# Own norm by TensorE from squares of x_own, slots interleaved from the third own tile, separate raw and low weights, four rotated-key buffers

### Which function is being tuned?

```python
n = rmsnorm(x, g_attn)                     # fp32, 1024 prompt tokens and 8 x 16 sample tokens, D = 1024
qa, ka, va, qb, kb, vb = split(n @ w_in)   # rope on qa, ka, qb, kb
h = x + concat([swa_with_sinks(qa, ka, va), rmsnorm(diff_attn(qb, kb, vb), g_subln) * (1 - lam_init)]) @ w_out
h = h + cross_attn(rmsnorm(h, g_cross), *mem_kv(mem, g_mem, w_xkv), w_xq) @ w_xo
h = h + square(relu(rmsnorm(h, g_mlp) @ w_up)) @ w_down
y = rmsnorm(h, g_final)

def rmsnorm(x, g):
    return x * rsqrt(mean(x * x, axis=-1) + EPS) * g
```

### Which lines change?

The own norm no longer comes from rows of x (`x_rows` 0 and `x_tail`, loaded and squared on ScalarE with an accumulated sum); ScalarE squares `x_own`, which is loaded anyway, into `x_sq`, and TensorE sums over the partitions (new step `so`). The list of steps starts slots behind the second own tile and puts own tiles 4 and 5 behind both slots 3. Units 0, 1, 7 and 8 have their raw form in buffers 9 and 6, and their low parts go to `both_lo`, which overwrites nothing. `slot_k` has four buffers. Keys are turned one long step later instead of two or three. The loads come in another order, and the turns of the attention are spread.

```diff
@@ -86,56 +86,67 @@
                 later(3, "vt", u)
 
 
+    def slot_out(u, n):
+        add("slot_out", u, n)
+        later(1, "kt", u, n)
+
     def slot(u, n):
         big("slot", u, n)
-        if u < U_VB:
-            add("slot_out", u, n)
-            later(KEYS_LATER, "kt", u, n)
+        slot_out(u, n)
 
     def both_slots(n):
         add("slot", 0, n)
         big("slot", 1, n)
+        if n + 2 <= SLOTS:
+            add("x_slot", n + 2)
         for u in range(2):
             add("slot_out", u, n)
-            later(2, "kt", u, n)
+            later(1, "kt", u, n)
 
     add("setup")
+    add("so")
+    add("sum_own")
     add("x_own")
     add("hi", 0, 0); add("hi", 0, 1)
+    add("diag", "own")
     own(0)
-    add("sum_own")
+    add("rb", "own", 0)
+    add("lo", 0, 0); add("lo", 0, 1)
+    add("x_slot", 1)
     own(1)
-    add("diag", "own")
-    add("x_slot", 1)
-    add("lo", 0, 0); add("lo", 0, 1)
+    add("hi", 1, 0)
+    big("slot", 0, 1)
+    add("hi", 1, 1)
+    add("lo", 1, 0)
     own(2)
-    add("hi", 1, 0); add("hi", 1, 1)
+    add("x_slot", 2)
+    add("lo", 1, 1)
     own(3)
-    add("rb", "own", 0)
     add("x_sum", 1)
-    add("x_slot", 2)
-    own(4)
-    add("lo", 1, 0); add("lo", 1, 1)
+    big("slot", 1, 1)
+    add("x_slot", 3)
+    slot_out(0, 1)
     add("x_sum", 2)
-    own(5)
-    slot(0, 1)
-    add("hi", 2, 0); add("hi", 2, 1)
-    slot(0, 2)
-    add("lo", 2, 0); add("lo", 2, 1)
-    add("x_slot", 3); add("x_sum", 3)
-    slot(1, 1)
+    big("slot", 0, 2)
+    slot_out(1, 1)
+    slot_out(0, 2)
     slot(1, 2)
     add("consts")
-    add("x_slot", 4); add("x_sum", 4)
+    add("x_slot", 4)
+    add("x_sum", 3)
+    both_slots(3)
+    own(4)
+    add("hi", 2, 0); add("hi", 2, 1)
+    own(5)
+    add("lo", 2, 0); add("lo", 2, 1)
+    add("x_sum", 4)
+    both_slots(4)
     slot(U_KVA, 1)
-    both_slots(3)
-    add("x_slot", 5)
-    for n in range(4, SLOTS + 1):
+    add("x_sum", 5)
+    for n in range(5, SLOTS + 1):
         if n < SLOTS:
             add("x_sum", n + 1)
         both_slots(n)
-        if n + 2 <= SLOTS:
-            add("x_slot", n + 2)
     for t in range(2 * U_QA, 2 * U_VB):
         own(t)
...
@@ -183,13 +194,17 @@
     f()
     for hd in range(NH):
         score_pair(diff_step(hd, 0))
+        if hd == 1:
+            turn(1)
+        elif hd == 2:
+            turn(diff_step(0, 1))
         f()
         add("comb", diff_step(hd, 1))
         if hd == 0:
-            turn(0); turn(1)
+            turn(0)
         elif hd == 1:
             add("AVswa", 0); add("AVswa", 1)
-        if hd:
+        else:
             turn(diff_step(hd - 1, 1))
     f()
     turn(diff_step(NH - 1, 1))
...
@@ -288,15 +303,16 @@
 CROSSED = ("AVx", 1)
 RAW_TIMES = [[(None, U_END)], [(None, U_END)], [(None, U_END)],
              [(None, U_VB - 1), (("T", diff_step(3, 1), 1), U_END)], [(CROSSED, U_END)],
-             [(("AV", 1), U_MV1 - 1), (CROSSED, U_END)], [(None, U_VB), (("AV", 1), U_END)], [(CROSSED, U_END)], [(CROSSED, U_END)],
+             [(("AV", 1), U_MV1 - 1), (CROSSED, U_END)], [(None, U_VB + 1), (("AV", 1), U_END)], [(CROSSED, U_END)], [(CROSSED, U_END)],
              [(None, U_END)]]
 HI_TIMES = [[(None, U_END)], [(None, U_END)], [(None, U_VB - 1), (("AV", 1), U_MV0), (CROSSED, U_END)],
             [(None, U_VB - 1), (("AV", 1), U_END)], [(("AVsd", 1), U_END)]]
 
-FIRST_RAW = [0, 1, 2, 3, 9, 2, 6, 0, 1]
+FIRST_RAW = [9, 6, 2, 9, 6, 2, 3, 9, 6]
+PAIRED = (0, 1, U_VB, U_VB + 1)
...
+        if times is RAW_TIMES and u in PAIRED:
+            used[slot] = at["own", 2 * u + 1]
+            used[FIRST_HI[u]] = LAST[u]
...
-        if u < N_IN:
-            after.setdefault(at["own", 2 * u + 1], []).extend((("lo", u, 0), ("lo", u, 1)))
-        else:
-            after.setdefault(long_steps[min(p + 1, max(p, first - 2))], []).append(("lo", u, 0))
-            after.setdefault(long_steps[min(p + 2, max(p, first - 2))], []).append(("lo", u, 1))
...
+TABLE_HEAD = 5 * KD + P
...
-        slot_k = over("slot_k", p_at + 12288, [P, 2, UC])
+        slot_k = over("slot_k", p_at + 12288, [P, 4, UC])
...
-        x_tail = over("x_tail", t_at + 7808, [P, D])
...
-            return both_lo[:, RAW[u][0]] if u in paired else w_lo_s[RAW[u][0]]
+            return both_lo[:, HI[u][0]] if u in PAIRED else w_lo_s[RAW[u][0]]
...
-                    if u == FIRST_RAW.index(6):
-                        sp.wait_ge(s_consts, 1)
+                        sp.wait_ge(s_summed, SLOTS)
+                    for v_ in PAIRED:
+                        if v_ < u and free == ("own", 2 * v_ + 1) and RAW[v_][0] == RAW[u][0]:
+                            sp.wait_ge(s_whi, HALF_HI["hi", v_, 1] + 1)
+                            sp.wait_ge(s_wlo, HALF_LO["lo", v_, 1] + 1)
...
                 def load_rows(n):
-                    if n >= 2:
-                        sp.wait_ge(s_summed, 1 if n == 2 else n)
+                    if n >= 3:
+                        sp.wait_ge(s_summed, n - 2)
                     sp.dma_start(x_rows[:, n % 2, :], a["x_rows"][n]).then_inc(s_rows[n], 16)
 
                 for x in STEPS:
                     kind = x[0]
                     if kind == "setup":
-                        n_gains = TABLE["gains"][1]
                         for n in range(X_PARTS):
                             ks = slice(n * KD // X_PARTS, (n + 1) * KD // X_PARTS)
                             sp.dma_start(h[:, ks, :], a["x_own"][:, ks, :]).then_inc(s_xown[n], 16)
-                        sp.dma_start(table[:, 0:n_gains], a["table"][:, 0:n_gains]).then_inc(s_gain, 16)
+                        sp.dma_start(table[:, 0:TABLE_HEAD], a["table"][:, 0:TABLE_HEAD]).then_inc(s_gain, 16)
                         for n in range(FIRST_PARTS):
                             ks = slice(n * KD // FIRST_PARTS, (n + 1) * KD // FIRST_PARTS)
-                            sp.dma_start(w_raw[0][:, ks, :], a["w_first"][n].rearrange("p (k c) -> p k c", c=UC)).then_inc(s_first[n], 16)
-                        load_rows(0)
-                        sp.dma_start(x_tail[P - 32:P, :], a["x_tail"]).then_inc(s_rows[SLOTS + 1], 16)
+                            sp.dma_start(w_raw[FIRST_RAW[0]][:, ks, :], a["w_first"][n].rearrange("p (k c) -> p k c", c=UC))\
+                                .then_inc(s_first[n], 16)
+                        load_slot(1)
                         load_unit(1)
-                        sp.dma_start(table[:, n_gains:], a["table"][:, n_gains:]).then_inc(s_table, 16)
-                        load_slot(1)
-                        load_unit(2)
                         load_slot(2)
+                        sp.dma_start(table[:, TABLE_HEAD:], a["table"][:, TABLE_HEAD:]).then_inc(s_table, 16)
                         load_rows(1)
                         sp.dma_start(slot_rope, a["slot_rope"]).then_inc(s_const, 16)
+                        load_rows(2)
+                        load_slot(3)
                         sp.dma_start(vector, a["vector"].partition_broadcast(P)).then_inc(s_const, 16)
-                        for n in range(3, SLOTS + 1):
+                        load_unit(2)
+                        load_slot(4)
+                        load_rows(3)
+                        load_slot(5)
+                        load_rows(4)
+                    elif kind == "x_sum" and x[1] + 4 <= SLOTS:
+                        n = x[1] + 4
+                        if n > 5:
                             load_slot(n)
-                            load_rows(n - 1)
-                        load_unit(4)
-                        load_unit(6)
-                        load_rows(SLOTS)
-                        sp.dma_start(mask_raw, a["masks"]).then_inc(s_mask, 16)
-                        load_unit(3)
+                        load_rows(n)
+                        if n == SLOTS:
+                            sp.dma_start(mask_raw, a["masks"]).then_inc(s_mask, 16)
+                    elif x == ("x_sum", SLOTS):
+                        load_unit(FIRST_RAW.index(3))
...
+                    if kind == "so":
+                        for col, ts in ((0, slice(0, P)), (1, slice(DECS, OWN))):
+                            for k in range(KD):
+                                once(("squares", k * X_PARTS // KD), s_xsq, k * X_PARTS // KD + 1)
+                                last = mm(out[:, col:col + 1], x_sq[:, k, ts], ones[:, 0:1], col == 0 and k == 0,
+                                          k == KD - 1)
+                    elif kind == "own":
...
-                        square_rows(0, x_rows[:, 0, :], sums[:, 0:1])
-                        square_rows(SLOTS + 1, x_tail[P - 32:P, :], sums[P - 32:P, SLOTS + 1:SLOTS + 2])
+                        for n in range(X_PARTS):
+                            ks = slice(n * KD // X_PARTS, (n + 1) * KD // X_PARTS)
+                            act.wait_ge(s_xown[n], 16)
+                            nc.scalar.activation(x_sq[:, ks, :], h[:, ks, :], ACT.Square).then_inc(s_xsq, 1)
```

(88 more changed lines are left out.)

### What did one profiled run look like?

How to read it: one execution, slowest core, us unless ns; L and a number is a source line. 1 busy time by engine, 2 the same in 40 slices (tenths; PEclk the granted TensorE clock), 3 DMA queues, 4 the chain that set the end, 5 groups by cost and what they waited for, 6 DMA issues and landing times.

```text
span 449.6 us, 8265 instructions; the slowest of 8 cores (443.4 to 450.2 us)
## 1 busy us (share of the span) xinstructions
PE 421.5 (94%) x3063; PEld 392.4 (87%) x3063; DVE 135.9 (30%) x335; ACT 126.8 (28%) x295; POOL 58.5 (13%) x89
## 2 busy tenths in 40 slices
PE   7797988999799999999999999999799999999993
PEld 7797867998466787999999998999799999999993
DVE  1275824226942520651511612111031111001102
ACT  1636432172244441661123402322021111001100
POOL 0005223332000000250312500001000000000000
PEclk9898998999899999986999999999999999999997
DMA  7996734460000227895458643459997777770001
GB/s 198 321 250 234 252 112 187 160 216 0 2 1 1 93 95 280 284 284 189 177 200 276 202 178 108 176 176 298 337 335 282 280 271 273 262 272 36 2 0 52
DMA packets 16374, 82.67 MB, mean 184 GB/s; under 512 B 2896, under 2 KB 4576, under 8 KB 7888
## 3 DMA queue, kind: packets, MB, share of 16 engines
q1 hardware_dynamic: 16336, 82.15, 55.0%
HBM read 80.55 MB, written 1.70 MB: 183 GB/s over the span
## 4 chain that ended last, share of the span: by engine, by line
PE 80%; DMA 11%; DVE 3%; issue 3%; ACT 2%; SPq 0%; DVEq 0%; POOLq 0%; POOL 0%; ACTq 0%
PE banks L816 78%; DMA x_rows<-in_x_rows 4%; DMA out_mem_v<-mv 3%; PE banks L820 2%; DMA w_raw<-in_w 2%; DMA w_raw<-in_w_first 2%; DVE both_lo L1355 1%; ACT both_hi L1111 1%; DVE negmax L1448 1%; DVE x_lo L1364 0%; DVE y L1536 0%; ACT x_rows L1116 0%; SPq L744 0%; POOLq L712 0%; POOL slot_k L1646 0%
## 5 line engine op out<-in xcount | busy, mean ns | idle before, releaser
L816 PE MATMUL banks<-act_a,w_raw 128*128 128x144 f32 x928 | 119.3, 289 | 7.8 <-DVE hidden L1390 3.4
L816 PEld LDWEIGHTS banks<-act_a,w_raw 128*128 128x128 f32 x928 | 116.8, 192 | 9.4 <-issue 8.8
L816 PE MATMUL banks<-hidden,w_raw 128*128 128x144 f32 x512 | 62.9, 286 | 0.0
L816 PEld LDWEIGHTS banks<-hidden,w_raw 128*128 128x128 f32 x512 | 62.8, 190 | 0.0
L816 PE MATMUL banks<-both_hi,x_hi 128*128 128x512 f32 (+1 forms) x128 | 50.0, 391 | 4.6 <-DVE both_lo L1355 2.7
L816 PE MATMUL banks<-both_hi,x_lo 128*128 128x512 f32 (+1 forms) x128 | 48.5, 379 | 0.0
L816 PE MATMUL banks<-both_lo,x_hi 128*128 128x512 f32 (+1 forms) x128 | 48.5, 379 | 0.0
L816 PEld LDWEIGHTS banks<-both_hi,x_hi 128*128 128x128 f32 x128 | 25.6, 200 | 10.3 <-issue 6.5
L816 PE MATMUL banks<-act_b,w_raw 128*128 128x144 f32 x256 | 31.7, 286 | 0.0
L816 PEld LDWEIGHTS banks<-act_b,w_raw 128*128 128x128 f32 x256 | 31.5, 190 | 0.0
L816 PEld LDWEIGHTS banks<-both_hi,x_lo 128*128 128x128 f32 x128 | 25.7, 201 | 4.2
(11 more groups left out here) (211 smaller groups left out, 566.4 us busy)
## 6 DMA issues: line engine op xcount, KB each, us to landing
w_raw<-in_w SPq DMA_DIRECT2D x60, 1024.0 KB, 5.9
x_rows<-in_x_rows SPq DMA_DIRECT2D x8, 512.0 KB, 7.2
x_raw<-in_x_slots SPq DMA_DIRECT2D x7, 512.0 KB, 12.6
w_raw<-in_w_first SPq DMA_DIRECT2D x4, 256.0 KB, 6.9
ck_diff<-in_ck_diff SPq DMA_DIRECT2D x1, 1024.0 KB, 4.8
xm_raw<-in_mem SPq DMA_DIRECT2D x1, 1024.0 KB, 6.0
cv_diff<-in_cv_diff SPq DMA_DIRECT2D x1, 1024.0 KB, 5.7
mem_rows<-in_mem_rows SPq DMA_DIRECT2D x1, 1024.0 KB, 6.0
```

The lines of the kernel that those rows point to most:

```text
L816: return nc.tensor.matmul(out, lhs, rhs, start=start, stop=stop, skip_group_check=True)
```

### How fast was the old version?

| | |
|---|---|
| median of 3 runs | 467.56 us (452.88 to 467.85) |
| profiled execution, its own time | 452.71 us |
| its span (slowest core) | 450.2 us, cores 443.4 to 450.2 |
| TensorE busy | 421.5 us, 94% of the span |
| VectorE, ScalarE, GpSimd busy | 135.9, 126.8, 58.5 us |
| chain that ended last | TensorE 80%, DMA 11%, VectorE 3%, issue 3%, ScalarE 2% |
| granted clock of TensorE | mean 0.967; 0.70 between 70 and 80 us |
| moved by DMA | 82.67 MB, 184 GB/s on average |

### Faster or slower?

The edit saved 1.2% of the run time.

The changed kernel took 448.34 us (median of 4 runs, 448.15 to 449.2). Against the kernel before the ratio is 0.9881, 95% interval 0.9837 to 0.9925: 1.2% faster.

The account below looks back on a forecast made before the run. TensorE was taken to bound the kernel, idling in known places in the first 130 us. Terms 2.5 + 2.5 + 4.5 - 3 = 6.5 us, less about 1 us for new waits, took 452.7 us to 447.2 us, range 440 to 457.

Parts of the forecast that it names:

- The low parts of the last pair: Last weight pair, before 130 us: low parts made right behind the high parts give back 2.5 of 2.7 us.
- The rest after 130 us keeps its old time: After about 130 us the diff alters only the order of two turns, so the rest should take its old time.
- The sums of squares cost 3 us: Ahead of the first own product: 32 records take about 4.8 us, some 2 us hides, about 3 on the path.
- The new early order wins back 4.5 us: Early part: a slot between own products wins back 4.5 of 6.8 us of w_raw and rope_b, needing 0.5 MB against 1 MB.
- Four key buffers and earlier slots win 2.5 us: Early part: four key buffers and earlier slot loads give back 2.5 of the 3.0 us of x_lo and slot_k.
- the new waits: Turns of keys follow one product later instead of two or three, VectorE must be ready; about 1 us taken off.
- what could turn it the other way: Early part: 4.8 us of sums wholly on path, unit 0 low parts behind norm, key turns stalling slot pairs; near 462 us.

### Why the prediction came close in its total and missed in its steps

**The time.** The forecast was 447.2 us, worked out as 5.5 us off the 452.7 us of the profiled execution, which is 1.2%; measured were 448.34 us and a ratio of 0.9881. The steps do not carry it: of five only one was right in mechanism and size, and that the errors of the others nearly cancel is luck. Against the median given before, 467.56 us, 447.2 us reads as a gain of over 4%, which no run shows; the forecast should have said in which terms it counted.

**The main cause, outright.** The kernel became 1.2% faster because the low parts of the last weight pair (units 7 and 8) are made early and because the turns of the attention are spread, against an early part that became 3.7 us longer. With the low parts late again and all else changed the kernel took 452.33 us, ratio to before 0.9985 (0.996 to 1.001); with the old order of turns and all else changed 451.89 us, 0.9985 (0.995 to 1.0019). Either part taken back cancels the gain. Between the first row maximum of the window attention and that of the cross-attention the change won 7.4 us (168.0 to 160.6, mean of the cores), and the traces name 7.1 of it: the wait for the low parts 2.7, waits in the attention 1.4 net (1.0 and 0.9 gone, 0.5 new), and clock 3.0, as the lower level lasted 11.1 us in this stretch before and 5.1 after. With only these two parts put into the kernel before (and its loads in another order), the stretch took 160.9 us.

**The low parts of the last pair: 2.5 us forecast, right in mechanism and size.** The wait of TensorE for both_lo of 2.7 us vanished, and came back with 2.7 us when the low parts were made late. With them late the kernel was 4.1 us behind by the memory stage, as six of eight cores granted 0.91 or less between 110 and 130 us, but a shorter stretch at the lower clock near 200 us gave that back, and by the cross-attention it was 2.9 us behind. The size of 2.5 stands.

**The rest after 130 us keeps its old time: wrong.** The order of the turns was dismissed in one sentence, though its code is part of the diff. It removes two waits of TensorE for ScalarE, 0.8 us for the copy of turned probabilities (`turned`) and 0.9 us for that of the window attention's result (`act_b`), and brings a new one of 0.5 us (`v_new`): in the code all of these go in turn through the same two banks, and what follows directly has to wait for the copy, where a step apart finds its bank free. With the old order of turns and all else changed, both waits were back and the new one gone. The order also goes with a shorter stretch at the lower clock near 200 us: 8.5 us in the mean of the cores with the old turns, 5.1 with the new, at half speed 1.7 us. Together 2.9 us; by the row maximum of the cross-attention the cores differed by 3.0 us (274.3 against 271.3).

**The sums of squares cost 3 us: mis-sized, 4.3.** The product time was near (4.8 us forecast, 4.13 measured), but 2 us were to hide in the wait for the first weights. That wait was only 1.1 us (0.9 of it in the row from which the 2 us were read), and a new one came behind the sums: they end at 12.45 us, the gain is applied to x_own behind them on VectorE, which takes its steps in order, and the own products begin at 13.76 us, 1.3 us later. So 4.1 + 1.3 - 1.1 = 4.3 us, and in the mean of the cores the own products began 4.2 us later (8.8 against 13.0). With 13 of the 16 products left out (3.4 us), the first row maximum came 4.1 us earlier and the kernel took 444.95 us, ratio 0.9804 (0.977 to 0.9837).

**The new early order wins back 4.5 us: oversized, 3.0.** The waits for loads (4.4 us) and for the rotation (2.4 us) did go. In their place TensorE waited 3.8 us for x_lo. A slot between own products needs fewer bytes, but it needs the low part of unit 0, and that stands on VectorE behind the own norm, hence behind the sums. These rows of the changed kernel's chain of waits show it (start, us, what):

```profile
18.75 0.23 DVE rstd L1579
...
20.55 2.06 DVE both_lo L1389 x5
22.61 1.15 DVE x_lo L1398
```

With 13 of the 16 products left out the chain ended 4.2 us earlier (first slot product at 19.91 us against 24.10), and the wait stayed at 3.6 us. The step counted the bytes of the new order and not its dependences. The 3.0 us is the difference of these waits on the slowest core of each profile (over the cores of before the wait for loads was 2.8 to 5.2 us); no run had the new order without the sums.

**Four key buffers and earlier slots win 2.5 us: right in what they remove, but 1.4 us were lost, as the new waits were priced at 1 us.** The old waits there, 1.9 us for x_lo and 1.1 for slot_k, hung on the two buffers: GpSimd had to wait until TensorE had turned the key before last, VectorE waited for GpSimd, and the split of x stood behind on VectorE. The timelines of both in the kernel before (start, us, what, idle before):

```profile
66.77 0.72 POOL L1646 TENSOR_TENSOR slot_k<-slot_a,slot_b 128x256 f32<-128x256 f32 x1 [5.18 <-PE banks L820]
67.59 0.48 DVE L1416 SCALAR_TENSOR_TENSOR slot_a<-banks,rstd_slot,slot_rope 128x256 f32<-128x256 f32 x1 [4.90 <-POOL slot_k L1646]
68.51 1.26 DVE L1364 TENSOR_TENSOR x_lo<-x_raw,x_hi 128x1024 fp32r<-128x1024 f32 x1
```

With four buffers GpSimd's waits for TensorE in front of slot_k, 25.0 us in all up to 140 us, are gone. In place of the 3.0 us came 4.4 us for slot_k, for which the forecast had set aside 1 us. The split of x for slot n + 2 now stands on VectorE ahead of the rotations of slot n, and waits itself for ScalarE. The timeline of VectorE, kernel after:

```profile
51.30 1.22 DVE L1398 TENSOR_TENSOR x_lo<-x_raw,x_hi 128x1024 fp32r<-128x1024 f32 x1 [3.85 <-ACT x_hi L1142]
52.45 0.48 DVE L1450 SCALAR_TENSOR_TENSOR slot_a<-banks,rstd_slot,slot_rope 128x256 f32<-128x256 f32 x1
```

With this split put back behind the rotations and all else changed, the longest wait fell from 2.8 to 1.3 us, all of them from 4.4 to 2.4, and the first row maximum came 3.8 us earlier.

**The sums of the parts.** Up to the first row maximum the forecast won 4.5 + 2.5 - 3 - 1 = 3.0 us. By the waits it is 3.0 - 1.4 - 4.3 = 2.7 us lost, which is what the two slowest cores differ by (111.7 against 108.9), and in the mean of the cores 3.7 us (110.7 against 107.0). Behind it 2.5 us were forecast and 7.0 us came (339.9 to 332.9 us to the end of the span, mean of the cores). Of these the two runs that took a part back give 3.1 us to the low parts (end at 446.7 against 443.6) and 2.8 to the turns (446.4); about 1 us belongs to neither alone. The forecast had named what could turn it the other way: the sums wholly on the path, and the low parts of unit 0 behind the norm on VectorE. Both came, at 4.3 and 3.8 us, and what kept the kernel from ending slower is the gain in the attention and behind it, 7.0 us where the forecast had 2.5. The kernel before with the early low parts and the new turns alone bears this out: 438.9 us in the mean of six cores, against 443.6 us for the full change, and one timed execution of 443.3 us against 450.3. So the early part of the change costs time; how much rests on that one profile and one timing.

**What stays open.** Ahead of the first own product the change lost 4.2 us; from there to the first row maximum it won 0.5 us in the mean of the cores (98.2 to 97.7), where the waits of the slowest cores say 1.6. Some 0.6 us of the difference is clock (9.8 us at the lower level before, 11.0 after, at half speed); the rest is in no wait that was told here. And why the lower clock near 200 us lasts between 3.4 and 10.2 us by core and kernel, at equal work, was not found; it makes 2.6 us of the mean gain (10.2 against 5.1 us at half speed). With the old turns it lasted 8.5 us, with the late low parts 2.1, so it can't be given to either part with certainty.

### What carries over to other kernels?

When a diff moves steps in a list that several in-order engines share, follow the first new step through every engine's row of steps before counting bytes: here a split put ahead of a rotation on VectorE cost 3.8 us, more than the 3.0 us of waits that four buffers took away. No part of a diff may be called "only order" without looking at which engine's copy frees the bank that the next step takes. And where a total matches, check the terms at milestones that both kernels share; a total that was off by 1.1 us hid an early loss of 3.7 us and a later gain of 7.

### What did the runs show of the hardware?

A wait can cost more than its length, since the clock may fall behind it. The changed kernel waited 2.8 us near 52 us and was then granted 0.66 for five, and TensorE was idle for part of the stretch ahead (stretch, its length, busy time of PE, PEld, DVE, ACT, POOL, granted clock, DMA share, GB/s):

```profile
50.00:55.00 5.00, 2.15 (x17) 1.72 (x15) 3.26 (x8) 1.20 (x2) 1.17 (x2) 1.00 0.14 57
55.00:60.00 5.00, 4.58 (x21) 4.48 (x22) 0.43 (x2) 4.42 (x11) 0.27 (x1) 0.66 0.00 0
```

With the wait halved, to 1.3 us, the fall was gone from all eight cores. But not every wait of this length does it: behind the one of 2.7 us for the low parts near 120 us the clock fell on six of eight cores in the changed kernel with late low parts, and on two of eight (3 and 6) in the kernel before. The Trainium skill, "TensorE: Matmul & The Clock Gate", section "What's actually happening", says that "the default state is throttled, and activity releases the throttle"; this stretch agrees: behind five us with TensorE busy for 2.15 the grant was 0.66, and between 60 and 65 us, busy again, it was 1.00. The one near 200 us does not fit it so simply: there the kernel before was busy for 17.00 of 17 us, and the granted clock was 0.71. In it TensorE did the attention products of the sample tokens, 48 of them of 16 or 64 columns (6.6 of the 17 us); that these are the cause was not tried.
